# Output projection, feed-forward and gated input projection as one block per layer

**Trace summary.** The page is one execution under the profiler, slowest core; times in us unless marked ns, Lnnn a source line. Parts: engine busy times, 40 slices in busy tenths (PEclk is TensorE's granted clock), DMA queues, the critical chain, the costliest instruction groups (busy, mean ns, idle before and its releaser), DMA issues. The chain is left out here.

```text
span 3365.9 us, 56416 instructions
## 1 busy us (share of the span) xinstructions
PE 3157.9 (94%) x23837; PEld 2963.2 (88%) x23837; DVE 1588.1 (47%) x1611; ACT 1258.4 (37%) x1270; POOL 269.3 (8%) x214
## 2 busy tenths in 40 slices
PE   7999999985789999999999999958899999999999
PEld 6898999863479999999999999845499999999999
DVE  5643344466544444334443444664635443344433
ACT  5432245354643433233432433244124332333322
POOL 0000000027920000000000000024100000000000
PEclk9999999988999999999999999978799999999999
DMA  6556444247744454455544445204654554555543
GB/s 221 163 165 208 139 156 133 96 143 238 245 159 151 155 167 166 163 164 167 168 164 163 153 163 164 96 26 160 224 168 139 166 169 165 163 164 166 169 165 129
DMA packets 317566, 541.98 MB, mean 161 GB/s; under 512 B 18277, under 2 KB 115551, under 8 KB 316136
## 3 DMA queue, kind: packets, MB, share of 16 engines
q1 hardware_dynamic: 316728, 534.45, 48.6%
q10 hardware_dynamic: 624, 4.46, 0.3%
HBM read 519.59 MB, written 27.55 MB: 163 GB/s over the span
## 5 line engine op out<-in xcount | busy, mean ns | idle before, releaser
L551 DVE TENSOR_TENSOR project_weights_low<-ring_x,project_weights_high 128x2048 fp32r<-128x2048 f32 x344 | 788.5, 2292 | 1182.2 <-ACT project_weights_high L454 1182.1
L454 ACT ACTIVATE project_weights_high<-ring_x 128x2048 fp32r<-128x2048 f32 x344 | 658.8, 1915 | 1251.8 <-PE project_banks L382 1251.8
L380 PE MATMUL project_banks<-high,project_weights_high 128*128 128x288 f32 x2560 | 761.4, 297 | 27.6 <-DVE project_weights_low L541 23.8
L381 PE MATMUL project_banks<-low,project_weights_high 128*128 128x288 f32 x2560 | 760.0, 297 | 0.0
L382 PE MATMUL project_banks<-high,project_weights_low 128*128 128x288 f32 x2560 | 759.7, 297 | 0.0
L380 PE MATMUL project_banks<-up_high,project_weights_high 128*128 128x288 f32 x2048 | 605.4, 296 | 0.0
L381 PE MATMUL project_banks<-up_low,project_weights_high 128*128 128x288 f32 x2048 | 605.2, 296 | 0.0
L382 PE MATMUL project_banks<-up_high,project_weights_low 128*128 128x288 f32 x2048 | 605.1, 295 | 0.0
L380 PEld LDWEIGHTS project_banks<-high,project_weights_high 128*128 128x128 f32 x2560 | 486.6, 190 | 29.3 <-DVE project_weights_low L541 24.5
L381 PEld LDWEIGHTS project_banks<-low,project_weights_high 128*128 128x128 f32 x2560 | 486.2, 190 | 0.0
L382 PEld LDWEIGHTS project_banks<-high,project_weights_low 128*128 128x128 f32 x2560 | 485.1, 190 | 0.0
(11 more groups left out here) (519 smaller groups left out, 3023.6 us busy)
## 6 DMA issues: line engine op xcount, KB each, us to landing
ring_x<-in_w_up_dram SPq DMA_DIRECT2D x128, 1024.0 KB, 5.5
ring_x<-in_w_down_dram SPq DMA_DIRECT2D x128, 1024.0 KB, 5.0
ring_x<-in_gla_w_in_dram SPq DMA_DIRECT2D x40, 1024.0 KB, 5.0
h<-in_cache_nsa_kv_dram SPq DMA_DIRECT2D x256, 128.0 KB, 2.4
ring_x<-in_w_out_dram SPq DMA_DIRECT2D x32, 1024.0 KB, 5.0
ring_x<-in_nsa_w_in_dram SPq DMA_DIRECT2D x28, 1024.0 KB, 5.1
ring_x<-in_w_mem_kv_dram SPq DMA_DIRECT2D x16, 1024.0 KB, 5.4
sp_keys_values<-in_cache_nsa_kv_dram SPq DMA_DIRECT2D x64, 256.0 KB, 3.9
```

Source lines behind the costliest of these rows:

```text
L380: nc.tensor.matmul(bank, w_high, moving_high[:, kt], start=(kt == 0), stop=False)
L381: nc.tensor.matmul(bank, w_high, moving_low[:, kt], start=False, stop=False)
L454: nc.scalar.activation(weights_high[:, c % 2], g.ring[:, c % RING], ACT.Copy).then_inc(rounded, 1)
L551: nc.vector.tensor_tensor(weights_low[:, c % 2], g.ring[:, c % RING], weights_high[:, c % 2].bitcast(F32), ALU.subtract).then_inc(split, 1)
```

**Old kernel.**

- median of 3 runs: 3368.33 us (3366.17 to 3374.08)
- profiled execution, its own time: 3367.7 us
- its span in the trace: 3365.9 us
- TensorE matmuls busy: 3157.9 us (94%), 23837 instructions
- VectorE busy: 1588.1 us (47%)
- ScalarE busy: 1258.4 us (37%)
- mean granted TensorE clock: 0.963
- ScalarE rounding of a weight chunk (L454), mean: 1915 ns, 344 times
- VectorE split of a weight chunk (L551), mean: 2292 ns, 344 times
- DMA: 541.98 MB, mean 161 GB/s

**Computes.**

```python
for i in range(DEPTH):                      # DEPTH = 2
    h = rms_norm(y, g_mix[i])
    ...                                     # h @ nsa_w_in (i = 0) or h @ gla_w_in (i = 1), attention -> att
    y = y + att @ w_out[i]                  # 2048 x 2048
    y = y + sq_relu_mlp(rms_norm(y, g_mlp[i]), w_up[i], w_down[i])

def sq_relu_mlp(h, w_up, w_down):           # 2048 x 8192 and 8192 x 2048
    return jnp.square(jax.nn.relu(h @ w_up)) @ w_down
```

**Modification.** The output projection becomes the first job of the feed-forward's block in both layers, and in the first layer the gated layer's input projection becomes its last job. So three boundaries between blocks go: one behind each output projection and one ahead of the gated input projection. A job that is normed may now follow another; semaphores on the earlier job's emptied banks (`earlier.banks_free`) and used weights (`g.weights_used`) order the reads of the tokens, the overwriting of the rounded tokens and the squares written into the banks. The last emptying of the earlier job moves ahead of the sum of squares in VectorE's second chunk. The up parts and the gated layer's tensors get fixed addresses where the mixer's tensors end, and the gated job's swish uses the tile `positive`.

```diff
@@ project_programs
-    assert earlier is None or not normed
+    follows = earlier is not None and normed
+    assert not follows or (earlier.groups == chunks and moving is earlier.out)
...
-    squares = positive if kind == "square relu" else g.h[:, 0:WTILES]
+    squares = positive if positive is not None else g.h[:, 0:WTILES]
@@ sync
         if few is not None:
+            if few_at is not None:
+                sp.wait_ge(g.weights_used, base)
             sp.dma_start(w_few[:], ...).then_inc(few_loaded, 16)
@@ scalar
         def square_moving(c):
             if normed:
                 wait(act, added, c - 1)
+                if follows and c:
+                    act.wait_ge(earlier.banks_free, earlier.groups)
                 nc.scalar.activation(own_squares if c else squares[:], moving[:, tiles_of(c)], ACT.Square
                                      ).then_inc(squared, 1)
...
                     if earlier is not None:
                         act.wait_ge(g.weights_used, base - 1)
+                    if follows:
+                        act.wait_ge(earlier.banks_free, 1)
                     for k in range(WTILES):
...
                 if is_first(n) and moving is not None:
+                    if follows:
+                        act.wait_ge(g.weights_used, base - chunks + c + 1)
+                        act.wait_ge(earlier.banks_free, c + 1)
                     round_moving(c).then_inc(moving_rounded, 1)
@@ vector
                 nc.vector.tensor_tensor(weights_low[:, c % 2], g.ring[:, c % RING],
                                         weights_high[:, c % 2].bitcast(F32), ALU.subtract).then_inc(split, 1)
+                if c == 1 and is_first(n) and earlier is not None:
+                    earlier.vector_leave()
                 if is_first(n) and normed:
                     dve.wait_ge(squared, c + 1)
...
-                if c == 1 and is_first(n) and earlier is not None:
-                    earlier.vector_leave()
@@ gated_projection, new
+def gated_projection(g, a, parts, few_at):
+    gate_col = 2 * GLA_KW + GLA_VW
+    w_in = a.gla_w_in[0]
+    return ((10, KT, chunks_of(w_in), ("copy", g.p)),
+            dict(moving=g.x, parts=parts, late=(4, chunks_of(w_in, GATE_RANK)), gain=VEC["g_mix"] + KT, normed=True,
+                 few=(w_in, gate_col, GATE_RANK, g.gates), few_at=few_at,
+                 swish=(R_TILE, [VEC["gla_g_o"] + n % ET for n in range(V_TILES)])))
@@ linear_layer
-        base = project(nc, g, base, 10, KT, chunks_of(w_in), ("copy", g.p), moving=g.x,
-                       late=(4, chunks_of(w_in, GATE_RANK)), gain=VEC["g_mix"] + KT, normed=True,
-                       few=(w_in, gate_col, GATE_RANK, g.gates),
-                       swish=(R_TILE, [VEC["gla_g_o"] + n % ET for n in range(V_TILES)]))
@@ feed_forward
-        base = project(nc, g, base, 4, KT, chunks_of(a.w_out[layer]), ("add", g.x), moving=g.h, parts=parts,
-                       next_chunks=up_chunks[0], out_loaded=None if layer else g.x_loaded)
-        mixer.close()
-        up = [sb(f"up_{name}{layer}", half) for name in ("high", "low")]
-        jobs = []
+        up = [nc.alloc_sbuf_tensor_at(f"up_{name}{layer}", [P, half, TOKENS], F32R,
+                                      offset=g.mixer_at + n * up_size)
+              for n, name in enumerate(("high", "low"))]
+        jobs = [((4, KT, chunks_of(a.w_out[layer]), ("add", g.x)),
+                 dict(moving=g.h, parts=parts, next_chunks=up_chunks[0], out_loaded=None if layer else g.x_loaded))]
         for n in range(2):
...
+        if layer == 0:
+            few_at = gated_tensors(nc, g, g.mixer_at)
+            assert few_at + 3 * KT * GATE_RANK * 4 <= g.mixer_at + 2 * up_size
+            jobs.append(gated_projection(g, a, parts, few_at))
         base = projects(nc, g, base, jobs)
```

More of the change, by code:

```diff
@@ L250, in projects @@
         positive = ctx.enter_context(nc.sbuf_tensor(f"project{base}_positive", [P, 4, TOKENS], F32)) \
-            if jobs[0][0][3][0] == "square relu" else None
+            if any(job[3][0] == "square relu" for job, _ in jobs) else None
         weights = [None, None]
@@ L283, in project_programs @@
                      moving=None, parts=None, next_chunks=None, late=(0, None), gain=None, normed=False, few=None,
-                     also=None, out_loaded=None, swish=None):
+                     also=None, out_loaded=None, swish=None, few_at=None):
     chunks = k_tiles // WTILES
@@ L299, in project_programs @@
         few_src, few_col, few_n, few_out = few
[L300 to L309, removed]
+        if few_at is None:
+            w_few = ctx.enter_context(nc.sbuf_tensor(f"project{base}_few", [P, KT, few_n], F32))
+            few_high, few_low = (ctx.enter_context(nc.sbuf_tensor(
+                f"project{base}_few_{name}", [P, KT, few_n], F32R)) for name in ("high", "low"))
+        else:
+            size = KT * few_n * 4
+            w_few = nc.alloc_sbuf_tensor_at(f"project{base}_few", [P, KT, few_n], F32, offset=few_at)
+            few_high, few_low = (nc.alloc_sbuf_tensor_at(
+                f"project{base}_few_{name}", [P, KT, few_n], F32R, offset=few_at + (1 + n) * size)
+                for n, name in enumerate(("high", "low")))
+    sem = counters(nc, ctx, f"project{base}_")
+    banks_free, rounded, split, first_rounded, first_split, moving_rounded = map(sem, (
+        "banks_free", "rounded", "split", "first_rounded", "first_split", "moving_rounded"))
+    lows = None
+    if kind == "square relu":
+        positive_squared, square_rounded, lows = map(sem, ("positive_squared", "square_rounded", "lows"))
+    if normed:
+        squared, added, summed, mean, root, inverse = map(sem, (
+            "squared", "added", "summed", "mean", "root", "inverse"))
+    if few is not None:
+        few_loaded, few_rounded, few_split, few_done = map(sem, (
+            "few_loaded", "few_rounded", "few_split", "few_done"))
     if swish is not None:
@@ L314, in project_programs @@
         swish_groups = range(swish_first // 4, (swish_first + len(swish_gains)) // 4)
-        inverse_swish = ctx.enter_context(nc.sbuf_tensor(f"project{base}_swish", [P, 4, TOKENS], F32))
-        swish_exped, swish_link, swish_done = map(counters(nc, ctx, f"project{base}_swish_"), ("exped", "link", "done"))
+        inverse_swish = positive if positive is not None else ctx.enter_context(
+            nc.sbuf_tensor(f"project{base}_swish", [P, 4, TOKENS], F32))
+        swish_exped, swish_link, swish_done = map(sem, ("swish_exped", "swish_link", "swish_done"))
     rms = g.rstd[:].rearrange("p (a n) -> p a n", a=2)
@@ L593, in project_programs @@
     programs.groups, programs.banks_free, programs.end = groups, banks_free, base + groups * chunks
-    programs.lows = lows if kind == "square relu" else None
+    programs.out = out
+    programs.lows = lows
     return programs
@@ L3284, in sparse_layer, with gated_tensors @@
     return base
+def gated_tensors(nc, g, at):
+    size = 4 * TOKENS
+    g.h = nc.alloc_sbuf_tensor_at("h1", [P, KT, TOKENS], F32, offset=at)
+    g.p = nc.alloc_sbuf_tensor_at("gla_projected", [P, 6 * GLA_KT + MEM_HEADS, TOKENS], F32,
+                                  offset=at + KT * size)
+    return at + (KT + 6 * GLA_KT + MEM_HEADS) * size
+def gated_projection(g, a, parts, few_at):
[5 more added lines that the diff above has]
+                 swish=(R_TILE, [VEC["gla_g_o"] + n % ET for n in range(V_TILES)])))
 def linear_layer(nc, g, a, base):
-    gate_col = 2 * GLA_KW + GLA_VW
     with ExitStack() as ctx:
-        sb = lambda n, s: ctx.enter_context(nc.sbuf_tensor(f"gla_{n}", s, F32))
-        g.p = sb("projected", [P, 6 * GLA_KT + MEM_HEADS, TOKENS])
-        w_in = a.gla_w_in[0]
-        base = project(nc, g, base, 10, KT, chunks_of(w_in), ("copy", g.p), moving=g.x,
-                       late=(4, chunks_of(w_in, GATE_RANK)), gain=VEC["g_mix"] + KT, normed=True,
-                       few=(w_in, gate_col, GATE_RANK, g.gates),
-                       swish=(R_TILE, [VEC["gla_g_o"] + n % ET for n in range(V_TILES)]))
+        ctx.enter_context(nc.sbuf_tensor("gla_projected_space", [P, 6 * GLA_KT + MEM_HEADS, TOKENS], F32))
         with ExitStack() as inner:
@@ L3308, in linear_layer, with feed_forward @@
             linear_outputs(nc, g, a, chunks_of(a.w_out[1]), base)
-    return base
-def feed_forward(nc, g, a, base, layer, next_chunks, mixer):
+def feed_forward(nc, g, a, base, layer, mixed):
     half = FT // 2
@@ L3318, in feed_forward @@
     down_chunks = [chunks_of(w_down[n * half * P:(n + 1) * half * P]) for n in range(2)]
+    up_size = half * TOKENS * 4
     with ExitStack() as ctx:
-        sb = lambda n, tiles: ctx.enter_context(nc.sbuf_tensor(n, [P, tiles, TOKENS], F32R, side="right"))
-        parts = [sb(f"{name}{layer}", KT) for name in ("high", "low")]
-        base = project(nc, g, base, 4, KT, chunks_of(a.w_out[layer]), ("add", g.x), moving=g.h, parts=parts,
```

(27 more changed lines are left out.)

**After the run.** Run time went down by 0.69%.

| | before | after |
|---|---|---|
| median | 3367.87 us (4 runs, 3366.17 to 3374.08) | 3344.93 us (4 runs, 3343.20 to 3346.27) |
| profiled execution's span | 3365.9 us | 3341.4 us |
| mean granted clock | 0.963 | 0.965 |

The ratio is 0.9931, with a 95% interval of 0.9919 to 0.9943: the change takes 22.9 us off. In a second comparison, with 6 runs of the same kernel beside 29 of the kernel before, it is 0.9938 (0.9925 to 0.9952), 3345.11 against 3366.50 us.

The account below looks back on a forecast made before the run. TensorE was taken to bound the kernel around the change. Removing three boundaries at 5.7 to 6.4 us each, 17 to 19 us, less 0 to 1 us of new idle at each, gave 3350.5 us, range 3345.5 to 3357.

Parts of the forecast that it names:

- The direction and the place: Three removed block boundaries interrupt TensorE; preparing the next job's first chunk during the last one closes them; 0.94 for faster.
- The sum of what is removed: At each of three boundaries, 3.96 us idle plus 2.4 us slow matmuls: 5.7 to 6.4 us, 17 to 19 in all.
- The new idle: VectorE's last addition and waiting squares delay the next job's third chunk: 0 to 1 us of idle at each place.
- everything else is the same work: Outside the three boundaries the work stays the same, and the loads stay ahead.
- The half clock: Behind each boundary's gap TensorE runs slowly; about 19 matmuls are missing, some 2.4 us.
- The strongest way to a slower kernel: Preparation does not overlap; addition, squares and sum follow in series; each boundary gains about 3.8 us: 3380 us; slower 0.02.

**Why the prediction was nearly right in size and wrong in part of its cause.**

**The direction and the place hold.** I said that TensorE bounds this stretch, that three boundaries between blocks interrupt it, and that ScalarE and VectorE would prepare the next job's first chunk while TensorE works on the last one. The main cause of the gain is just that preparation ahead. With one wait added, so that the block stayed joined but ScalarE began only after the last chunk, the kernel took 3365.6 us, against 3345.1 for the kernel with the change and 3366.5 for the kernel before on the same chip: 20.5 us hang on when that rounding starts. Leaving out the meeting of the engines shortened the gap from 3.96 to 2.53 us in that kernel, but gained nothing on balance.

**The sum of what is removed was a little low.** I counted 3.96 us of idle and 2.4 us of slow matmuls, 5.7 to 6.4 us a boundary, 17 to 19 us in all. Read from the distance of five chunks across each boundary, against 6.37 us per undisturbed chunk, the boundaries cost 6.71, 6.41 and 6.52 us, 19.6 in all, just above the upper end of that sum.

**The new idle came inside what I allowed, though the count behind it was off.** For the added order (the last emptying ahead of the squares) I took off 0 to 1 us at each place. It costs 0.39 us a place, 1.2 us in all: I had counted the third chunk ready 0.1 us before TensorE wants it, and it was ready at 1084.47, where the next matmul was due at 1084.25 and came at 1084.53. So the net gain of the boundaries is 18.45 us, where my point stood for 17.8. In a second trace of the same kernel it is 18.47.

**The step that failed is "everything else is the same work".** I put the time outside the three boundaries at no change. The measured gain is 22.9 us in the first comparison and 21.4 in the second, and the boundaries give 18.45 of it, so 4.5 and 2.9 us came from outside them. Had nothing come from there, the time would have been 3367.9 - 18.45 = 3349.4 us, well inside the range.

Part of it is shown. The matmuls of the down projections take 1.6 us less in all five traces of kernels with the new addresses (28 chunks in 178.08 us) than in the one of the kernel before (178.45 us), and the gated input projection 0.4 us more. What is left, 3.3 and 1.7 us, stays open. It may be variation between executions: in code that the change does not touch, the stretch from the first projection to the output projection took 672.5 us in the trace of before and between 669.0 and 674.3 in the five others, and the gated layer's stretch behind its input projection 268.1 to 271.9. With the three boundaries put back and the new addresses kept, the kernel took 3366.0 us, 0.9996 (0.9988 to 1.0005) of the kernel before. That leaves room for the 1.2 us, and for at most 4 us altogether. Beside this kernel, which has the new addresses too, the kernel with the change is 20.9 us faster, and their traces show 18.7 of that at the boundaries. The intervals agree: the first ratio, 0.9919 to 0.9943, is 19.2 to 27.3 us and excludes a gain of 18.45 alone, but holds 18.45 + 1.2; the second, 0.9925 to 0.9952, is 16.2 to 25.2 us and holds both.

The range had no name for this. The largest gain that my terms add up to is some 19 us, or 3349 us; the lower end of 3345.5 gave another 3.6 us or so without saying for what, and that was 0.6 us too little.

**The half clock was not a cost of its own.** I booked 2.4 us a boundary to TensorE's slow clock behind the gap. With the boundaries in place and idle matmuls in the gap, the granted clock stood at 1.00 through the first chunk, and TensorE then waited 1.94 us for the second chunk; the kernel became 6.6 us slower, not faster (2.5 us of that are read at the boundaries, the rest is open). In the kernel before, ScalarE begins the second chunk only behind four quarters, the squares and four token tiles, and VectorE has it split 8.5 us after the first matmul (1078.96 to 1087.47). The first chunk's matmuls take 6.4 us at full clock, and took 8.95, 8.0 and 8.8 us behind the three boundaries; behind the second, where they were done first, TensorE waited 0.42 us for the second chunk. So the two limits lie within 0.6 us of each other, and taking away the slow clock alone gives at most 0.4 us a place. The change removes both, because it starts the whole series some 8 us earlier with respect to TensorE (6.3 us before its last matmul of the old job ends instead of 1.7 us behind it). So the 2.4 us were the right size for a reason that I had not seen, which was luck. The Trainium skill, "TensorE: Matmul & The Clock Gate", Terms, puts the penalty of a throttled stretch at its length times (1 - K/N), half of it at the half clock. The steps of the matmuls agree roughly (0.24 against 0.13 us, so 45% of the slow stretch), but the kernel that held the clock shows that the penalty is not what would be won back here.

**The strongest way to a slower kernel** was that the preparation would not overlap and that the emptying, squares and sum would stand in series; I gave it 3380 us. The kernel whose ScalarE was made to wait is close to that case, and it took 3365.6 us. I had added the whole series to an unchanged gap. The gap was shorter (2.53 us in place of 3.96), and only 1.68 us of the series reached TensorE, at the third chunk, so a boundary cost 6.85 us on average where it cost 6.55 before.

**What to carry to other kernels.**

In this kernel, joining two blocks was worth what could be prepared ahead across the seam; leaving out the meeting of the engines gained nothing by itself. Look at which instruction of the next job may start while the last one still runs, and check the second and third chunk as well as the first. Before slow matmuls behind a gap are counted as a gain, ask when their next input is ready; where that is as late as the slow matmuls end, a faster clock only turns them into a wait. And where a change moves a whole kernel by some 20 us of 3,400, compare the traces stretch by stretch: the boundaries of the kernel with the change agreed to 0.02 us from trace to trace, untouched code of many small steps varied by up to 5.4. A small difference that repeats in every trace, as the 0.37 us per 28 chunks of the down projections did, is not such variation, even where the change seems to leave the work alone.

**What the runs showed of the hardware.**

Put into the gaps at the boundaries, idle matmuls held the granted clock at 1.00 through the boundary, but a wait of 1.94 us one chunk later was followed by a stretch at 0.70, with 0.24 us from matmul to matmul, behind two of three boundaries. In the joined block that prepared nothing ahead, an idle time of 2.53 us was followed by 0.62. After the change, where 0.39 us are lost at each place, the clock stayed at 1.00. I had expected that work in the gap would settle the matter; it moved the fall of the clock to the next wait. The Trainium skill's page on the clock gate, section "HAM oscillation — how this bites in real kernels", tells of a kernel whose waits for loads throttle TensorE again and again; here the waits were for ScalarE and VectorE, and with the preparation moved ahead 0.39 us a place are left of them. The same matmuls of the down projections ran at 6.373 us per chunk in one kernel and at 6.360 in five traces of kernels whose tensors lie at other addresses, with a granted clock of 1.00 in both.
